# Differential attention: norm work spread over steps, head turns first in a step, values behind the next turn, output norms in the following stage

### What does this kernel compute?

```python
q = rms_norm(dq.reshape(b, s, DIFF_HEADS, 2, DIFF_QK), q_g)
k = rms_norm(dk.reshape(b, s, DIFF_HEADS, 2, DIFF_QK), k_g)
...
logits = jnp.einsum('bhqmd,bhmkd->bhmqk', qb, k_t).astype(f32) * scale
logits = logits + bias[None, :, None]
logits = jnp.where(allowed[None, None, None], logits, NEG_INF)
probs = jax.nn.softmax(logits, axis=-1)
attn = (probs[:, :, 0] - lam * probs[:, :, 1]).astype(v_t.dtype)
return jnp.einsum('bhqk,bhkd->bhqd', attn, v_t)
...
o = rms_norm(from_blocks(o), out_g) * (1.0 - lam_init)
```

### What does the change do?

The preparation of a head is split into two sides. The norm side now has its two squares and its two sums in separate steps, and it is called two steps ahead on ScalarE and one step ahead on VectorE. The parts side (the half turns, and the high and low parts) starts in a head's step 4 rather than 3, and it is called at the beginning of a step on all three engines. On TensorE the value products of a chunk are issued after the turn of the next chunk, be that of the same item or of the next item, and no longer directly after the chunk's own turn or the one behind it. On VectorE the factors and the combination of item n - 2 come first in step n (before: item n - 1, after the bias of item n), and the put is of item n - 4, behind the bias (before: n - 3). The output norms of all four heads run beside the latent attention, with one shared buffer of squares.

```diff
--- before.py
+++ after.py
@@ -190,7 +190,7 @@
         self.df_sets = [[tile(f"df_{n}{s}", 33 + 4 * s + i, dt=F32R) for i, n in enumerate(("qh", "ql", "kh", "kl"))]
                         for s in range(2)]
         self.toep = [tile("df_bias0", 50), tile("df_bias1", 42)]
-        self.df_squares = [tile(f"df_squares{i}", at_slot) for i, at_slot in enumerate((43, 43, 49, 49))]
+        self.df_squares = tile("df_squares", 49)
         self.df_at = [tile(f"df_at{i}", 44 + i) for i in range(2)]
         o = 4096 * 51 + 1024
         self.df_small = at("df_small", [P, 6, 8], o)
@@ -2026,9 +2026,7 @@
     def pe_diff_prepare(self, h):
 
         pe, staged = self.nc.tensor, self.diff_staged(h)
-        if h:
-            yield
-            yield
+        for _ in range(4 if h else 0):
             yield
         for n, half, bank in self.diff_halves(h):
             if half == 0:
@@ -2044,17 +2042,22 @@
     def act_diff_norms(self, h):
         act, res, staged = self.nc.scalar, self.res, self.diff_staged(h)
         if h >= 2:
+            act.wait_ge(*self.s("head_turned").at("diff", h - 1, 0, 1))
+        act.activation(staged[0], res[:, h, :], ACT.Square).then_inc(*self.s("df_squares").up(h, 0))
+        yield
+        if h >= 2:
             act.wait_ge(*self.s("head_turned").at("diff", h - 1, 1, 1))
-        act.activation(staged[0], res[:, h, :], ACT.Square).then_inc(*self.s("df_squares").up(h, 0))
         act.activation(staged[1], res[:, h + 4, :], ACT.Square).then_inc(*self.s("df_squares").up(h, 1))
+        yield
         yield
         act.wait_ge(*self.s("df_squares_summed").at(h))
         self.act_root(("diff", h), self.df_norms[:], self.df_norms[:], 64)
         yield
-        yield
 
     def act_diff_parts(self, h):
         act = self.nc.scalar
+        for _ in range(4 if h else 0):
+            yield
         qh, ql, kh, kl = self.df_sets[h % 2]
         if h >= 2:
             act.wait_ge(*self.s("df_scored").at(TT * (h - 1) - 1))
@@ -2065,16 +2068,14 @@
                 *self.s("head_hi").up("diff", h, n, half))
             yield
 
-    def act_diff_prepare(self, h):
-        yield from self.act_diff_norms(h)
-        yield from self.act_diff_parts(h)
-
     def dve_diff_norms(self, h):
         dve, res, staged = self.nc.vector, self.res, self.diff_staged(h)
         for n in range(2):
             dve.wait_ge(*self.s("df_squares").at(h, n))
             summed = dve.tensor_reduce(self.df_norms[:, n, :], self.groups(staged[n]), AX.X, ALU.add)
-        summed.then_inc(*self.s("df_squares_summed").up(h))
+            if n:
+                summed.then_inc(*self.s("df_squares_summed").up(h))
+            yield
         yield
         self.dve_rinv(("diff", h), self.df_norms[:])
         dve.wait_ge(*self.s("rinv").at(("diff", h)))
@@ -2095,35 +2099,27 @@
                                      ALU.subtract).then_inc(*self.s("head_lo").up("diff", h, n, half))
             yield
 
-    def dve_diff_prepare(self, h):
-        yield from self.dve_diff_norms(h)
-        yield from self.dve_diff_parts(h)
-
     def act_diff_normed(self, h):
         act = self.nc.scalar
         act.wait_ge(*self.s("df_put").at(TT * (h + 1) - 1))
         if h:
             act.wait_ge(*self.s("df_out_summed").at(h - 1))
-        act.activation(self.df_squares[h][:], self.res[:, h, :], ACT.Square).then_inc(*self.s("df_out_squares").up(h))
+        act.activation(self.df_squares[:], self.res[:, h, :], ACT.Square).then_inc(*self.s("df_out_squares").up(h))
         yield
-        if h >= 2:
-            yield
+        yield
         act.wait_ge(*self.s("df_out_summed").at(h))
         self.act_root(("diff out", h), self.df_out_norm[:], self.df_out_norm[:], P)
         yield
 
     def dve_diff_normed(self, h):
         dve = self.nc.vector
-        if h < 2:
-            yield
         dve.wait_ge(*self.s("df_out_squares").at(h))
         if h:
             dve.wait_ge(*self.s("df_normed").at(h - 1))
-        dve.tensor_reduce(self.df_out_norm[:], self.groups(self.df_squares[h][:], P), AX.X, ALU.add).then_inc(
+        dve.tensor_reduce(self.df_out_norm[:], self.groups(self.df_squares[:], P), AX.X, ALU.add).then_inc(
             *self.s("df_out_summed").up(h))
         yield
-        if h >= 2:
-            yield
+        yield
         self.dve_rinv(("diff out", h), self.df_out_norm[:])
         dve.wait_ge(*self.s("rinv").at(("diff out", h)))
         o3 = self.groups(self.res[:, h, :], P)
@@ -2153,7 +2149,9 @@
         pe.wait_ge(*self.s("df_lam_exp").at())
         side = self.sides([self.pe_diff_prepare(h) for h in range(1, DIFF_H)], TT)
         pe.wait_ge(*self.s("df_gains").at("mask"))
+        turned = None
         for step in range(N + 4):
+            side(step)
             n = step
             if n < N:
                 h, t = self.diff_item(n)
@@ -2189,10 +2187,11 @@
                         mm = pe.transpose(self.PS[:, 6, (b - 4 * c) * P:(b - 4 * c + 1) * P],
                                           H[:, 2 * (n % 4), self.chunk(b)], self.ident[:])
                     mm.then_inc(*self.s("df_turned").up(n, c))
-                    if c:
-                        self.pe_diff_values(n, c - 1)
-                self.pe_diff_values(n, t // 4)
-            side(step)
+                    if turned:
+                        self.pe_diff_values(*turned)
+                    turned = n, c
+            if step == N + 3:
+                self.pe_diff_values(*turned)
             for i in self.mla_up_beside(step - N):
                 self.pe_mla_up(i)
 
@@ -2242,9 +2241,12 @@
         for _ in self.act_diff_parts(0):
             pass
         self.act_split(U_UQ - 1 + RING)
-        side = self.sides([self.act_diff_prepare(h) for h in range(1, DIFF_H)], TT)
-        out = self.sides([self.act_diff_normed(h) for h in range(2)], TT)
+        norms = self.sides([self.act_diff_norms(h) for h in range(1, DIFF_H)], TT)
+        parts = self.sides([self.act_diff_parts(h) for h in range(1, DIFF_H)], TT)
+        norms(0)
+        norms(1)
         for step in range(N + 4):
+            parts(step)
             n = step - 3
             copies = self.act_diff_copies(n) if 0 <= n < N else iter(())
             next(copies, None)
@@ -2258,9 +2260,7 @@
                                    accum_out=self.df_small[:, s, 2 + m:3 + m]).then_inc(*self.s("df_exp").up(n, m))
                     next(copies, None)
             next(copies, None)
-            side(step)
-            if step >= TT + 8:
-                out(step - TT - 8)
+            norms(step + 2)
             if 0 <= step - (N - 6) < 3:
                 self.act_latent_part(step - (N - 6))
             for i in self.mla_up_beside(step - N):
@@ -2295,9 +2295,24 @@
         dve.tensor_scalar(self.df_nlam[:], self.df_nlam[:], -LAM_INIT, None, ALU.add).then_inc(*lam.up("negated"))
         self.dve_split(U_UQ - 1 + RING)
         dve.wait_ge(*lam.at("negated"))
-        side = self.sides([self.dve_diff_prepare(h) for h in range(1, DIFF_H)], TT)
-        out = self.sides([self.dve_diff_normed(h) for h in range(2)], TT)
+        norms = self.sides([self.dve_diff_norms(h) for h in range(1, DIFF_H)], TT)
+        parts = self.sides([self.dve_diff_parts(h) for h in range(1, DIFF_H)], TT)
+        norms(0)
         for step in range(N + 4):
+            parts(step)
+            n = step - 2
+            if 0 <= n < N:
+                s, factor = n % 6, self.s("df_factor")
+                dve.wait_ge(*self.s("df_exp").at(n, 1))
+                dve.reciprocal(small[:, s, 4:6], small[:, s, 2:4]).then_inc(*factor.up(n, 0))
+                dve.wait_ge(*factor.at(n, 0))
+                dve.tensor_scalar(small[:, s, 6:7], small[:, s, 5:6], self.df_nlam[:], small[:, s, 2:3], ALU.mult,
+                                  ALU.mult).then_inc(*factor.up(n, 1))
+                cols, w = (self.diff_item(n)[1] + 1) * P, n % 4
+                p0, p1 = H[:, 2 * w, 0:cols], H[:, 2 * w + 1, 0:cols]
+                dve.wait_ge(*factor.at(n, 1))
+                dve.scalar_tensor_tensor(p0, p1, small[:, s, 6:7], p0, ALU.mult, ALU.add).then_inc(
+                    *self.s("df_weights").up(n))
             n = step
             if n < N:
                 h, t = self.diff_item(n)
@@ -2311,28 +2326,13 @@
                     dve.tensor_tensor_reduce(H[:, 2 * w + m, 0:cols], self.pair((2 * n + m) % 3)[:, 0:cols],
                                              self.toep[h % 2][:, (TT - 1 - t) * P:T], -1.0, 3e38, ALU.add, ALU.min,
                                              small[:, s, m:m + 1]).then_inc(*self.s("df_biased").up(n, m))
-            n = step - 1
-            if 0 <= n < N:
-                s, factor = n % 6, self.s("df_factor")
-                dve.wait_ge(*self.s("df_exp").at(n, 1))
-                dve.reciprocal(small[:, s, 4:6], small[:, s, 2:4]).then_inc(*factor.up(n, 0))
-                dve.wait_ge(*factor.at(n, 0))
```

(17 more changed lines are left out.)

### What did one profiled run look like?

The page is one execution under the profiler, slowest core; times in us unless marked ns, Lnnn a source line. Parts: engine busy times, 40 slices in busy tenths (PEclk is TensorE's granted clock), DMA queues, the critical chain, the costliest instruction groups (busy, mean ns, idle before and its releaser), DMA issues.

```text
span 3174.9 us, 35161 instructions
## 1 busy us (share of the span) xinstructions
PE 2996.1 (94%) x14780; PEld 2498.6 (79%) x14780; DVE 1572.5 (50%) x1986; ACT 1018.1 (32%) x1377; POOL 117.2 (4%) x66
## 2 busy tenths in 40 slices
PE   8999989997999999999999977899999999999998
PEld 6888878886788888887778856788878888888877
DVE  4256766524443443345642277577435454445454
ACT  3143445433211111112431166676322211212131
POOL 0011211022000000000100000000000000000000
PEclk9999989998999999999999978998999999999999
DMA  4101220032111111111121100000211111111122
GB/s 159 54 27 54 82 86 1 27 101 92 60 47 49 52 40 53 54 47 40 47 86 60 34 14 9 21 1 1 100 34 53 47 47 54 47 54 47 49 77 80
DMA packets 45805, 165.59 MB, mean 52 GB/s; under 512 B 5424, under 2 KB 5936, under 8 KB 45648
## 3 DMA queue, kind: packets, MB, share of 16 engines
q1 hardware_dynamic: 45648, 163.34, 15.7%
HBM read 142.09 MB, written 21.23 MB: 51 GB/s over the span
## 4 chain that ended last, share of the span: by engine, by line
PE 87%; DVE 7%; ACT 3%; issue 2%; DMA 0%; SPq 0%; ACTq 0%; DVEq 0%
PE PS L274 22%; PE PS L276 22%; PE PS L278 22%; PE PS L476 2%; PE PS L477 2%; PE PS L478 2%; PE PS L1184 2%; PE PS L699 2%; PE PS L2654 1%; PE PS L1154 1%; PE PS L1169 1%; PE PS L2208 1%; PE PS L2176 1%; DVE w_lo L268 1%; PE PS L2645 1%
## 5 line engine op out<-in xcount | busy, mean ns | idle before, releaser
L274 PE MATMUL PS<-u_hi_f,w_hi 128*128 128x512 f32 x1408 | 440.9, 395 | 27.2 <-DVE u_lo_f L395 15.1
L276 PE MATMUL PS<-u_lo_f,w_hi 128*128 128x512 f32 x1408 | 437.6, 392 | 0.0
L278 PE MATMUL PS<-u_hi_f,w_lo 128*128 128x512 f32 x1408 | 437.5, 392 | 0.0
L268 DVE TENSOR_TENSOR w_lo<-w_raw,w_hi 128x1024 fp32r<-128x1024 f32 x215 | 267.8, 1254 | 290.9 <-ACT w_hi L262 290.9
L262 ACT ACTIVATE w_hi<-w_raw 128x1024 fp32r<-128x1024 f32 x215 | 225.6, 1052 | 572.5 <-PE PS L278 431.8
L274 PEld LDWEIGHTS PS<-u_hi_f,w_hi 128*128 128x128 f32 x1408 | 266.7, 190 | 87.2 <-DVE w_lo L268 13.9
L276 PEld LDWEIGHTS PS<-u_lo_f,w_hi 128*128 128x128 f32 x1408 | 267.4, 190 | 56.4
L278 PEld LDWEIGHTS PS<-u_hi_f,w_lo 128*128 128x128 f32 x1408 | 266.8, 190 | 56.0
L274 PE MATMUL PS<-f_ah,w_hi 128*128 128x512 f32 x704 | 218.5, 392 | 10.3 <-DVE f_al L1687 10.3
L276 PE MATMUL PS<-f_al,w_hi 128*128 128x512 f32 x704 | 218.1, 391 | 0.0
L278 PE MATMUL PS<-f_ah,w_lo 128*128 128x512 f32 x704 | 217.9, 391 | 0.0
(11 more groups left out here) (381 smaller groups left out, 4980.1 us busy)
## 6 DMA issues: line engine op xcount, KB each, us to landing
w_raw<-in_weights SPq DMA_DIRECT2D x217, 512.0 KB, 3.6
H<-in_x_t SPq DMA_DIRECT2D x16, 512.0 KB, 4.4
stick_kept<-stick_stage SPq DMA_DIRECT2D x12, 512.0 KB, 2.9
mixer<-stick_kept SPq DMA_DIRECT2D x9, 512.0 KB, 6.9
p_kept<-p_stage SPq DMA_DIRECT2D x8, 512.0 KB, 4.0
h_kept<-H SPq DMA_DIRECT2D x8, 512.0 KB, 5.7
H<-h_kept SPq DMA_DIRECT2D x8, 512.0 KB, 7.2
p_pp<-p_kept SPq DMA_DIRECT2D x8, 512.0 KB, 6.4
```

The source lines that it names most:

```text
L268: dve.tensor_tensor(self.w_lo[i][:], self.w_raw[i][:], self.w_hi[i][:].bitcast(F32), ALU.subtract).then_inc(*self.s("w_lo").up(g))
L274: ins = e.matmul(banks[i], lh, rh[i], start=first, stop=False)
L276: ins = e.matmul(banks[i], lh, rl[i], start=False, stop=False)
L278: ins = e.matmul(banks[i], ll, rh[i], start=False, stop=last)
```

### How fast was the old version?

| | value |
|---|---|
| median of 3 runs | 3175.54 us (3169.97 to 3178.27) |
| the profiled execution's own time | 3176.49 us |
| its span | 3174.9 us |
| TensorE matmul busy, whole span | 2996.1 us (94%) |
| VectorE busy, whole span | 1572.5 us (50%) |
| ScalarE busy, whole span | 1018.1 us (32%) |
| differential attention, 1831 to 2010 us | TensorE busy 138.8, VectorE 127.7, ScalarE 107.1 of 179.0 us |

### What happened to the run time?

New time over old: 0.9980, so close to no change.

| | before | after |
|---|---|---|
| median | 3175.51 us (20 runs, 3169.55 to 3178.27) | 3168.57 us (20 runs, 3162.81 to 3171.35) |
| ratio to before | | 0.9980, 95% interval 0.9973 to 0.9987 |
| profiled execution, its span | 3176.49, 3174.9 us | 3169.7, 3168.1 us |
| mask products (the last product of each item's scores), first to last start | 163.5 us | 155.3 us |
| from there to the first turn of the latent attention | 46.7 us | 43.8 us |

The change made the kernel faster by 0.2%, some 7 us. In the two traces the differential attention became 8.2 us shorter and its run-out up to the latent attention 2.9 us; the latent attention became 4.4 us longer. What is ahead of the stage (it starts 1.7 us earlier) and what is behind it (1.6 us longer) nearly cancel.

What follows compares the result with a forecast made beforehand. The prediction took the order of short waits between engines in the differential attention as the bound. The stage, 179 - 43 + 20 + 7 = 163 us, less 4 us for norms, saves 12 us: 3163.5 us, range 3151 to 3177.

Steps and rivals of the forecast that it cites:

- Short waits bind, of which 43.2 us for ScalarE's copy would go: Differential attention: no engine is full; TensorE's largest wait, 43.2 us for ScalarE's copy before value products, nearly all goes.
- A ring through the put gives much of it back: Differential attention: first-chunk values of two-chunk items wait for the put behind both bias passes, giving back 20 us.
- The size of the ring in the widest steps: Widest attention steps: ring of 5.9 us against a 5.6 us period, so no gain expected there.
- Half turns first cost 1 to 3 us each: Widest steps with a half turn ahead of weights and bias: loss of 1 to 3 us, 6 to 8 in all.
- Narrow steps and steps with norms gain 1 to 2 us: Differential attention: these steps gain 1 to 2 us each, as the sums are split and two output norms leave.
- The output norms cost 4 us in the latent attention: Latent attention: both moved output norms charged 4 us, with TensorE idle there for 3.4 of 60 us.
- The other way, 3190 us: All sixteen two-chunk steps: ring longer by 2.5 us each and TensorE's clock falls, 3190 us; chance of slower 0.14.
- The sum: Whole kernel: differential attention stage 16 us less, output norms charged 4 us, so 12 us less.

### Why the prediction came out as it did

The main cause, outright: two gains just outweigh one loss, and much is given back where a put stands behind two bias passes. VectorE's new order by itself, weights first, made the kernel 0.78% slower than it was before the change. With the rest of the change but the value products still directly behind their turns (norm work spread, half turns first, output norms later) it was 0.42% slower. With the value products issued behind the next turn as well, which is the whole change, it was 0.20% faster. So along this path the new order costs 0.78%, the spread norm work and what goes with it returns 0.36%, and the late value products return 0.62%.

The late value products are no gain by themselves: with VectorE's old order and nothing else changed they made the kernel 0.49% slower, because the values of a two-chunk item then wait for a put that stands behind bias, factors and weights (26.5 us of such waits, 13.1 in the changed kernel). And the new order loses by itself since VectorE ends each step in a wait for the last value products, and the weights then hold up the bias. That the late products pay in the changed kernel because of VectorE's order is argued from these waits, not shown: a kernel with these two parts and without the rest was not timed.

- **Short waits bind, of which 43.2 us for ScalarE's copy would go.** Right in kind, wrong in size. The 43.2 us ahead of the value products add the idle time ahead of weight loads (24.9) to that ahead of products (18.3), which overlap; TensorE was without a product in flight for only 40.2 us of the whole 179 us stretch. Ahead of the products the wait was 18.3 us. After the change 7.3 us are still put down to the copy, but all four of these waits are for the put by the program, so the wait for the copy did go, and 13.1 us of waits for the put came. From the first to the last mask product TensorE's idle time fell by 3.8 us only (37.4 to 33.6), and its busy time by 4.4 us (126.5 to 122.1), at a granted clock of 0.86 in place of 0.80. The forecast had no gain by way of the clock.
- **A ring through the put gives much of it back.** Right as a mechanism. With the put moved between the two bias passes, nothing else changed, the attention fell from 155.3 to 142.2 us and the kernel from 0.9980 to 0.9959 of the one before.
- **The size of the ring in the widest steps.** This is the term that was mis-sized. The forecast had a ring of 5.9 us against a step of 5.6 us, so no gain and no loss, and a loss of 1 to 3 us where a half turn comes into it, 6 to 8 us in all. Measured, the six steps around the two turnarounds grew from 15.4 + 15.4 to 24.2 + 23.3 us, 16.7 us. In one of them the ring from one item's first bias pass to the next one's took 7.50 us (1863.12 to 1870.62): two passes and the put until the values 2.78, the values 1.24, and from the scores' start to the bias 3.48, not 2.16. The last term holds most of the excess. The granted clock was 0.57 during these scores, where it had been 1.00, and the forecast had taken their full-clock duration. Ahead of the first pass stood the low part of a half turn and the weights: the bias began 2.97 us behind the start of its mask product, where it had been 0.47 before, so the half turn, with the weights held up behind it, cost some 2.5 us, which is within the forecast for it. The whole step, from mask product to mask product, took 9.8 us.
- **Half turns first cost 1 to 3 us each.** Not borne out as a separate cost. With the half turns at the end of the step again the kernel was at 0.9988, the intervals overlap, and the turnarounds took 23.5 and 23.3 us. The half turn then stands between the values and the scores, where TensorE waited 1.56 us for its low part: it costs where it stands, and its place is worth nothing that was measured.
- **Narrow steps and steps with norms gain 1 to 2 us.** Right for half of them: items 0 to 6 and 16 to 22 took 7.4 and 9.1 us less for twelve steps, 1.2 and 1.5 us each. Items 9 to 16 took 6.0 us less for seven (0.9 each) and items 25 to 31 2.5 us less for six (0.4 each). What the spreading of the two sums is worth was not measured by itself. Together with the half turns and the output norms it took 16.7 us off the attention beside VectorE's new order (182.0 to 165.3 us, both with direct value products).
- **The output norms cost 4 us in the latent attention.** Right in size: it grew from 197.3 to 201.7 us and went back to 198.0 us with the two norms moved back. It did not come as idle time, by which the forecast had judged it (TensorE idle for 3.4 of 60 us): TensorE's idle time there grew by 0.6 us and its busy time by 3.8, at a granted clock of 0.86 against 0.89. In the whole the move was worth nothing that could be measured (0.9979 against 0.9980).
- **The other way, 3190 us.** It had the ring longer by 2.5 us in all sixteen two-chunk steps and a falling clock. Six steps lost 2.8 us each, the others together became 25.0 us shorter, and the mean clock of the attention rose.
- **The sum.** The forecast was 16 us less in the stage and 12 in all; the traces show 8.2 us less in the attention, 2.9 in its run-out, and 7 in all. The forecast of 3163.5 us had 3168.57 us in its range, but a gain above 0.3%, called the likeliest, did not come. That it came this near is in part luck: the sum took 43 us off for a wait that was 18.3 us ahead of the products, put 20 us on for the ring through the put, where the waits for the put came to 13.1 us, and had no term for VectorE's new order, which by itself lengthened the attention from 163.5 to 182.0 us.

The Trainium skill, "PSUM — Partial Sum Buffer", section "Engine vs sequencer instructions", says that the queues of ScalarE and VectorE are strict first in, first out. The traces agree: with VectorE's order alone changed, a bias whose scores were ready at 1898.99 us started at 1900.44 us, when the weights ahead of it in the queue ended.

What stays open: the late value products with VectorE's order and nothing else, what the spread norms are worth alone, and whether the put could move still earlier, since it must follow the value products of its own item; none was tried. Why the clock is low around the turnarounds is open as well. Waits of 1.33 and 2.34 us stood ahead of the slow scores, but with the half turns at the end of the step scores behind waits of 2.34 and 1.56 us ran at a granted clock of 1.00, and that step took 10.7 us all the same.

### What carries over to other kernels?

When a product is deferred to hide a wait, follow the buffer that it frees and that it needs: here one PSUM bank made the first product of an item wait for the drain of the previous one, so the drain's place in VectorE's queue, between two bias passes or behind them, was worth 13 us of the stage. Judge a reordering of two engines as one change, since either half alone may be slower than the start (1.0049 and 1.0078 here, 0.9980 for both with the norm work spread). Before a wait goes into a sum, see whether it counts one idle stretch twice, for the weight loads and for the products (43.2 us here, 18.3 ahead of the products). And give a ring a range for the clock: its scores took 3.48 us to the bias at a granted clock of 0.57 and 2.16 us at 1.00.

### What did the runs show of the hardware that was not expected?

The granted clock differed for the same items between kernels: 1.00 of full speed in 20 us of the kernel before, 0.79 in the matching 20 us after, where TensorE had waits of 1.33 and 2.34 us. At half rate a pair of 512-column score products took 0.63 us, and 0.40 us at full rate. Waits alone did not decide it: with the half turns at the end of the step the scores behind waits of 2.34 and 1.56 us ran at 1.00. Over the whole attention the clock went the other way, from 0.80 to 0.86 between the first and the last mask product, and TensorE's busy time for the same work fell from 126.5 to 122.1 us.
